# A reordered opening: c as transposed rows, x transposed early, warm-up matmuls, the dt product behind the first conv tile

### What does this kernel compute?

```python
# two layers; layer 0: Mamba-2 SSD and a dense SwiGLU, layer 1: latent attention and an expert SwiGLU
mod = c @ ada_w[i] + ada_b[i]                       # c (1, 1024), ada_w (1024, 6144)
shift1, scale1, gate1, shift2, scale2, gate2 = jnp.split(mod[:, None, :], 6, axis=-1)
h = rms_norm(x, norm1_g[i]) * (1.0 + scale1) + shift1       # x (1, 256, 1024)
...
# the SSD mixer begins
zxbcdt = h @ w_in
z, xbc, dt = jnp.split(zxbcdt, [SSD_D_INNER, SSD_D_INNER + SSD_CONV_DIM], axis=-1)   # 2048, 3072, 32 wide
xbc = jax.nn.silu(causal_dwconv(xbc, conv_w, conv_b))
dt = jax.nn.softplus(dt.astype(f32) + dt_bias.astype(f32))
...
```

### What does the change do?

c is loaded as 8 rows of 128 and transposed on PE. x is loaded behind two ada chunks, and its transposes run ahead of `mod(0)`, into four banks of their own. Three matmuls whose result is not read are put ahead of `mod(0)`, after six of the eight ada chunks. The first conv tile waits for each pair of split input tiles by itself, and the dt product follows that tile; the softplus on DVE follows the taps of the first and the second tile, and what uses it comes one tile later.

```diff
 pe.wait_ge(consts_landed, 16)
+pe.wait_ge(c_landed, 16)
+pe.transpose(t_bank()[:, 0:KD], c_rows[:, :], ident[0:KD, 0:KD]).then_inc(*n.made(t_full))
 pe.wait_ge(vectors_landed, 16 * N_VECTORS)
...
+pe.wait_ge(*n.next(xn_ready, NB))
+for i in range(KD // 2):
+    for j in range(2):
+        for b in range(NB):
+            k = 2 * i + j
+            last = pe.transpose(x0_banks[i][:, j * SEQ + b * P:j * SEQ + (b + 1) * P],
+                                xn[:, b, k * P:(k + 1) * P], ident)
+    last.then_inc(*n.made(x0_full))
+pe.wait_ge(ada_done, KD - 2)
+for _ in range(3):
+    pe.matmul(bank[0][:, :], ident, consts[:, 0:TILE], start=True, stop=True)
 mod(0)
 def dt_product():
-    wait_fill(n.done[id(t_full)])
...
-norm_to_T(xn, dt_product)
...
             for kk in range(KD // 2):
                 k = half * KD // 2 + kk
+                if ch == 0 and k % 2 == 0:
+                    pe.wait_ge(*n.next(lo_made))
...
-        if ch == 2:
+        if ch == 0:
+            dt_product()
+        if ch == 3:
             pe.wait_ge(*n.next(dt_ready))
...
-act.dma_start(c_cols[:, :], c.rearrange("o (k p) -> p (o k)", p=P), allow_slow_non_contiguous=True).then_inc(
-    c_landed, 16)
+act.dma_start(c_rows[:, :], c.rearrange("o (k p) -> (o k) p", p=P)).then_inc(c_landed, 16)
...
-dve.wait_ge(c_landed, 16)
+dve.wait_ge(*n.next(t_full))
+dve.tensor_copy(c_cols[:, :], tb()[:, 0:KD]).then_inc(*n.made(t_drained))
+dve.wait_ge(*n.last())
 for _ in range(4):
     dve_ada(dve, at)
...
-norm(0, 0, xn, 0 - AHEAD, first_third)
+norm(0, 0, xn, 0 - AHEAD, first_third, at_start=True)
...
-dve_split(dve, at, first["conv"] + 3)
-dve.wait_ge(*n.next(exp_ready, 2))
...
         # in DVE's loop over the conv tiles, after a tile's taps
-        if ch == 2:
+        if ch == 0:
+            soft_start()        # adds dt_bias, makes the argument of ACT's Exp
+        if ch == 1:
+            soft_end()          # waits for the Exp, then the 14 steps of the softplus and dt * a
+        if ch == 3:
             dve.wait_ge(*n.next(t_full))
...
-        if ch == 4:
+        if ch == 5:
...
         # SyncE
-        if s == 0:
+        if s == 2:
             sp.dma_start(xres[:, :, :], x[0].rearrange("(b p) d -> p b d", p=P)).then_inc(x_landed, 16)
```

### Where does the old version spend its time?

The page is one execution under the profiler, slowest core; times in us unless marked ns, Lnnn a source line. Parts: engine busy times, 40 slices in busy tenths (PEclk is TensorE's granted clock), DMA queues, the critical chain, the costliest instruction groups (busy, mean ns, idle before and its releaser), DMA issues.

```text
span 1714.0 us, 22239 instructions
## 1 busy us (share of the span) xinstructions
PE 1580.3 (92%) x7733; PEld 1320.9 (77%) x7733; DVE 1401.9 (82%) x1544; ACT 1064.2 (62%) x1274; POOL 82.6 (5%) x90
## 2 busy tenths in 40 slices
PE   1999888899997697899999999999999999999996
PEld 1897776778876576688788788788788888888885
DVE  4788677777676764798998998998998998998996
ACT  1474443343432431787887887887887777787773
POOL 0002350000000310000000000000000000000000
PEclk9999889899998797999999999999999999999998
DMA  9358309587793204699999999999999999999993
GB/s 317 100 177 310 126 13 356 182 308 276 261 342 96 98 1 148 217 358 350 351 360 349 348 364 350 342 365 353 339 363 344 347 371 338 347 362 351 350 364 121
DMA packets 196982, 480.69 MB, mean 280 GB/s; under 512 B 9906, under 2 KB 24512, under 8 KB 190784
## 3 DMA queue, kind: packets, MB, share of 16 engines
q1 hardware_dynamic: 191264, 478.69, 77.6%
q10 hardware_dynamic: 5664, 1.30, 0.4%
HBM read 478.92 MB, written 1.05 MB: 280 GB/s over the span
## 4 chain that ended last, share of the span: by engine, by line
PE 73%; DVE 10%; DMA 9%; ACT 4%; POOL 2%; issue 2%; DVEq 0%; POOLq 0%; ACTq 0%; SPq 0%
PE bank L545 58%; PE bank L595 4%; DVE acc L429 3%; DMA raw<-in_ffn_w_in_dram 3%; PE bank L524 2%; PE bank L809 2%; PE bank L816 2%; DVE wlo L415 2%; ACT whi L403 1%; DMA raw<-in_ssd_w_in_dram 1%; DMA raw<-in_ffn_w_out_dram 1%; DMA double<-in_moe_w_in_dram 1%; DMA raw<-in_ssd_w_out_dram 1%; DMA c_cols<-in_c_dram 1%; DVE hT L1250 1%
## 5 line engine op out<-in xcount | busy, mean ns | idle before, releaser
L452 DVE TENSOR_TENSOR wlo<-double,whi 128x1024 fp32r<-128x1024 f32 x448 | 536.6, 1223 | 41.4 <-ACT whi L443 25.0
L443 ACT ACTIVATE whi<-double 128x1024 fp32r<-128x1024 f32 x448 | 469.7, 1061 | 94.0 <-PE bank L545 90.6
L545 PE MATMUL bank<-whi,xeTh 128*128 128x512 f32 x896 | 362.7, 405 | 4.9 <-DVE wlo L452 4.9
L545 PE MATMUL bank<-whi,xeTl 128*128 128x512 f32 x896 | 350.0, 391 | 0.0
L545 PE MATMUL bank<-wlo,xeTh 128*128 128x512 f32 x896 | 349.4, 390 | 0.0
L452 DVE TENSOR_TENSOR wlo<-more_raw,whi 128x1024 fp32r<-128x1024 f32 x224 | 271.0, 1223 | 17.9 <-ACT whi L443 8.4
L403 ACT ACTIVATE whi<-raw 128x1024 fp32r<-128x1024 f32 (+1 forms) x142 | 145.4, 1050 | 206.5 <-DMA raw<-in_ffn_w_in_dram 56.7
L443 ACT ACTIVATE whi<-more_raw 128x1024 fp32r<-128x1024 f32 x224 | 237.2, 1063 | 51.8 <-PE bank L545 51.4
L415 DVE TENSOR_TENSOR wlo<-raw,whi 128x1024 fp32r<-128x1024 f32 (+1 forms) x142 | 171.1, 1229 | 80.4 <-ACT whi L403 79.7
L545 PEld LDWEIGHTS bank<-whi,xeTh 128*128 128x128 f32 x896 | 168.7, 188 | 44.8 <-DVE wlo L452 6.2
L545 PEld LDWEIGHTS bank<-wlo,xeTh 128*128 128x128 f32 x896 | 168.8, 188 | 39.1 <-issue 5.7
(11 more groups left out here) (306 smaller groups left out, 2004.5 us busy)
## 6 DMA issues: line engine op xcount, KB each, us to landing
double<-in_moe_w_in_dram SPq DMA_DIRECT2D x80, 2048.0 KB, 7.9
more_raw<-in_moe_w_in_dram SPq DMA_DIRECT2D x32, 2048.0 KB, 8.0
double<-in_moe_w_out_dram SPq DMA_DIRECT2D x32, 2048.0 KB, 9.1
raw<-in_ada_w_dram SPq DMA_DIRECT2D x48, 1024.0 KB, 5.2
more_raw<-in_moe_w_out_dram SPq DMA_DIRECT2D x24, 2048.0 KB, 8.5
raw<-in_ffn_w_in_dram SPq DMA_DIRECT2D x22, 1024.0 KB, 5.8
raw<-in_ssd_w_in_dram SPq DMA_DIRECT2D x20, 1024.0 KB, 5.4
raw<-in_ffn_w_out_dram SPq DMA_DIRECT2D x11, 1024.0 KB, 6.1
```

The source lines that it names most:

```text
L443: act.activation(whi[:, p % SPLIT_SLOTS, :], moe_raw(j), ACT.Copy).then_inc(hi_ready, 1)
L452: dve.tensor_tensor(wlo[:, p % SPLIT_SLOTS, :], moe_raw(j), whi[:, p % SPLIT_SLOTS, :].bitcast(F32), ALU.subtract).then_inc(lo_ready, 1)
L545: last = pe.matmul(view, xx, ww[:, kk * width + c0:kk * width + c1], start=(k == 0 and i == 0), stop=(k == ktot - 1 and i == 2))
```

### What were the times without the change?

| what | value |
|---|---|
| median of 3 runs | 1714.49 us (1712.4 to 1719.17) |
| profiled execution | span 1714.0 us |
| PE busy | 1580.3 us, 92% of the span |
| DVE busy | 1401.9 us, 82% |
| ACT busy | 1064.2 us, 62% |
| DMA | 280 GB/s over the span |
| chain that ended last, by engine | PE 73%, DVE 10%, DMA 9%, ACT 4% |

### Did it help?

Run time stayed within half a per cent, down by 0.36%.

The median of 20 runs is 1708.68 us (1702.69 to 1717.73), against 1714.49 us (1710.43 to 1722.27, 20 runs) before: a ratio of 0.9964, 95% interval 0.9951 to 0.9977. By the ratio that is 6.2 us (3.9 to 8.4); the medians differ by 5.8. The profiled execution spans 1706.3 us.

What follows compares the result with a forecast made beforehand. The prediction took a long serial chain to bound the first 67 us, with PE the limit from the conv on. Four terms of together 13 to 16 us, less 1 to 2 us, led to 1701.5 us, range 1696 to 1709.

Steps and rivals of the forecast that it cites:

- The four gains as listed: In the first 67 us: early c, faster partition sums, shorter wait before the conv, faster dt and conv start; together 13 to 16 us.
- an early c: Ada chain on DVE: c as eight rows lands long before 14 us; last chunk at 31 to 32 us, 5 us earlier.
- the fast pace that PE was to keep from the sums into the conv: Start of the conv on PE: its slow start, 144 x 0.017 = 2.4 us, mostly goes.
- The warm-up: Matmuls during the last two ada chunks make the partition sums faster: up to 3.5 of 7.00 us, likely 2 to 3.
- The first conv tile and dt: Between sums and conv, 7.6 us shrink to about 5; dt behind a conv tile saves 3.5 of 7.04 us.
- The softplus between tiles: On DVE between conv tiles, the softplus chain, about 4 us, holds up weight splits: 1 to 2 us back.
- The slower side that was named: Warm-up fails and delays sums, softplus stalls conv, later weight loads stay: about 1717 us; chance 0.03 slower by over 0.5%.
- the later loads: Later weight loads, released by the splits, should move forward with everything else; no size of their own given.

### Why was the prediction right in its direction and twice too large?

The forecast was 1701.5 us, 13 us less; 6.2 us (3.9 to 8.4) came off. The time lies in the range of 1696 to 1709 that was given, close to its upper end. The four gains as listed add up to 15.5 to 16.5 us, not to the 13 to 16 given, and to 13.5 to 15.5 less the 1 to 2 us against them, so the 13 us stood a little below their own terms. Two steps failed: the size of what an early c gives, and the fast pace that PE was to keep from the sums into the conv.

**Main cause of the result.** PE reaches the end of the conv 8.2 us earlier (its last matmul group starts at 124.1 instead of 132.3 us), and the rest of the kernel hands that on: 8.0 us are left at 654 us, and in eight of the ten profiles the stretch between these two points has the same length within 2.1 us. About 5 us come from earlier and faster partition sums (PE adding up the products of the ada chunks with c over the partitions), and about 3 from the new order of the first conv tile and the dt product. With the new order alone, c and warm-up undone, the conv ended 3.2 us earlier than before. With the dt product and the softplus put back and the rest kept, it ended 2.9 us earlier, in an execution whose sums were 2.1 us slower than in the changed kernel's profile: 3.2 + 2.9 + 2.1 = 8.2. That this fits to the tenth is luck, as that execution also reached its sums 0.5 us later.

**c as rows: the term that was missized.** An early c was to bring DVE's last ada chunk forward by 5 us, with the loads as the next limit. It gave 2.2 (34.6 instead of 36.8 us). c does come early, at 10.5 instead of 14.1 us on DVE; but then DVE waits four times, 4.6 us in all, for ada chunks, where it waited 2.8 us before. So the loads set the pace sooner than was estimated. Before, their rate fell to 27 and 13 GB/s in two slices of one microsecond around 17 us; in the changed kernel the same slices have 418 and 327, and that lull of two microseconds is about what the early c gained. With c loaded as columns again and nothing else undone, the ada chain ended at 36.5 us instead of 34.6. The packets of the execution fell by 1,024, from 196,982 to 195,958, and with c as columns again they were 196,981. Packets under 512 bytes fell by 1,032, from 9,906 to 8,874; c has 1,024 elements, and as rows it takes eight packets of 512 bytes. The Trainium skill says in "DMA: Bandwidth & Descriptors", Rules for kernel authors, that a strided last dim "Lowers to one descriptor per element", and the trace agrees, to within eight packets.

**The warm-up: right in mechanism, not dependable.** Three matmuls ahead of the sums were to take 2 to 3 us off their 7.00. They took 3.86 us in the profile, and 7.00 us with the three matmuls taken out, so it is the warm-up that does it. But in seven profiles of kernels that have it, the sums took 3.71, 3.86, 4.95, 5.04, 5.67, 5.92 and 6.99 us: 5.16 on average, a gain of 1.8 us rather than 3.1. In six of the seven the sums began at the full clock, but in four of these it fell 1.2 to 2.3 us later, while PE went through their one-column matmuls without a gap. In the seventh the warm-up was over 3.4 us before the sums could start, and the clock had fallen by then. With 1.8 the opening would gain 6.9 us, which is nearer to the measured 6.2; that is an inference from seven executions of five kernels.

**The first conv tile and dt: right, but not what follows.** The first conv matmul started 5.3 us behind the sums, as forecast (about 5, from 7.6), and the dt product behind the first tile took 3.49 us, as forecast (3.5 of 7.04). The step that failed is the 2.4 us that a fast first conv tile was to give back. The clock raised for the sums was taken to stay. The granted clock fell from 1.00 (2.4 GHz) to 0.50 (1.2 GHz) at 38.7 us, as the sums ended; PE then waited 5.3 us for the first split input at 0.50, and the first tile took 8.16 us where a tile at the full pace takes 5.76, the same 2.4 us as the slow start of the conv before. The idle time alone is not the cause, since in four other executions the clock fell inside the sums. With five more matmuls of 512 columns between the sums and the conv, the first tile ran at the full pace in both executions (5.75 and 5.76 us), so it is the clock that made it slow. Behind the dt product it fell once more, which the forecast did not have: the second tile took 7.33 us instead of 5.76, a loss of 1.6. With the dt products spread one by one between conv matmuls the granted clock stayed at 1.00 there.

**The softplus between tiles: about right.** 1 to 2 us were forecast against it; PE waited 0.9 us for a weight split that stood behind the softplus on DVE, and not at all with the dt product and the softplus put back ahead of the conv.

The sum by the trace: 2.2 (c) + 3.1 (sums) + 2.3 (first tile waits less) + 3.5 (dt) - 1.6 (second tile) - 0.9 (softplus) = 8.6 us, against 8.2 at the end of the conv; 0.4 stays unassigned. Against the forecast, 2.8 us are missing at c, 2.4 at the first tile and 1.6 at the second. The slower side that was named, in which the warm-up does not raise the pace, occurs in some executions, as the 6.99 us show; the later loads did move up, the first load on the chain behind the conv from 127.5 to 119.3 us.

**What stays open.** Whether a PE that stays busy from the sums to the conv would be worth its matmuls: with five more of them the conv ended 1.7 us earlier in one execution and 3 us later in another, with time ratios of 0.994 and 0.9964, the changed kernel's own being 0.9964 and 0.9965. And why two profiles of the changed kernel, equal within 0.2 us at the conv's end, differ by 10 us in their spans: 9.7 us of it arise between the conv and the last square of x at 644.0 and 653.7 us.

### What carries over to other kernels?

A wait that is taken off a chain is worth what the next release allows: look first at when the loads land that the freed engine will ask for. Price a faster TensorE pace for each block by itself; here blocks of narrow matmuls (one or 32 columns), with PE busy without a gap, lost it again in most executions. When a change moves the opening only, read its size at a fixed point soon behind it, since the span of one execution scattered by more than the change.

### What did the runs show of the hardware that was not expected?

- The clock's rise and fall do not come at the same point in each execution: three warm-up matmuls took 2.84 to 5.49 us and led to sums of 3.71 to 6.99 us. The Trainium skill says in "TensorE: Matmul & The Clock Gate", What's actually happening, that "the default state is throttled, and activity releases the throttle"; the rows agree with that, with sums of 7.00 us at 0.50 granted in both variants that left the warm-up out.
- Busy is not enough to keep the clock. Through 3.5 us of dt products (32 columns each) PE was busy without a gap. In seven profiles with this block behind the first tile, the clock fell to 0.50 within 0.5 us of its end in four and inside it in two; in one it stayed at 1.00. With the same products spread between the 256-column matmuls of a tile it stayed at 1.00 too, in the one profile of that kernel. The one-column matmuls of the sums lost the clock in the same way, 1.2 to 2.3 us after they began in four profiles. What decides is not shown.
- The granted clock of the profile before reads 1.00 from its first microsecond, yet its first conv matmuls follow each other at 0.21 us, the pace that goes with 0.50 in the profile after. The changed kernel's warm-up also reads 1.00, with its weight loads 0.85 us apart where another execution has 0.43. In an opening the spacing of equal matmuls is the safer reading. The Trainium skill warns in "TensorE: Matmul & The Clock Gate", Seeing it yourself, that clock events in traces were found unreliable; here the trace before agrees.
